# Reordering the last own-row blocks, the first two heads' scores and the attention gate's Silu in a hybrid attention and convolution step

## The edit

TensorE takes blocks 22 and 23 out of the place ahead of `score(0)`: block 22 (now in bank 2) follows `score(0)` and block 23 (now in bank 5) follows `score(1)`; the first `turn_p` waits until both are taken. The forget sums go ahead of block 19, and the last key turn stands behind block 20. On ScalarE the last `kt_high` goes ahead of the copy of the turned sums, and the attention gate's Silu goes behind head 3's exponential, with a reload of the Exp table. GpSimd takes over the selector `sel` and the own keys' gain (`k_out`) from VectorE. The conv normaliser is inverted and applied earlier on VectorE, ahead of block 18, and the attention gain is folded into the gating of each head pair.

```diff
         LAST = NT - 1
+        GATE_AT = 3
...
         def own_bank(b):
-            return 6 + b if b < 2 else 3 + b % 2
+            return 6 + b if b < 2 else {NOWN - 2: 2, NOWN - 1: SIDE}.get(b, 3 + b % 2)
...
             act.activation(gc[:, :, :], gc[:, :, :], ACT.Silu).then_inc(gates_made, 1)
+            kt_high(LAST)
             act.wait_ge(c_turned, 1)
...
             act.copy(neg_ct[0:2 * NH, 0:512], ps[0:2 * NH, 6, :]).then_inc(c_taken_act, 1)
-            kt_high(LAST)
-            act.wait_ge(block_taken, NOWN)
-            act.activation(ga[:, :, :], ga[:, :, :], ACT.Silu).then_inc(gates_made, 1)
             act.activation(warm[:, :], eps_c[:, :], ACT.Exp)
...
                 p_second(i - 1)
+                if i == GATE_AT:
+                    act.wait_ge(block_taken, NOWN)
+                    act.activation(ga[:, :, :], ga[:, :, :], ACT.Silu).then_inc(gates_made, 1)
+                    act.activation(warm[:, :], eps_c[:, :], ACT.Exp)
                 if i == 5:
...
             pool.wait_ge(chunk_made, 3 * NT)
+            for half in range(2):
+                first_of = sel_s[:, half * QS:P:QUAD].bitcast(F32)
+                ins = pool.tensor_copy(sel[:, half:NH:2, :], first_of.unsqueeze(2).to_broadcast([P, CJ, P]))
+            ins.then_inc(sel_made, 1)
+            pool.wait_ge(k_taken, 2 * NT)
+            pool.tensor_tensor(k_out[:, :].rearrange("p (h d) -> p h d", d=HD), kn[:, LAST % 2, :].rearrange("p (h d) -> p h d", d=HD),
+                               gk_row[:, :].unsqueeze(1).to_broadcast([P, NH, HD]), ALU.mult).then_inc(k_gained, 1)
             pool.memset(att_t[:, :, P:S0], 0.0).then_inc(gaps_zeroed, 1)
...
                                       k_inv[:, t, h0:h1].unsqueeze(2).to_broadcast([P, h1 - h0, HD]), ALU.mult).then_inc(k_taken, 1)
-                if t in (0, OWN):
+                if t == 0:
                     dve.wait_ge(k_taken, 2 * p + 2)
-                    out = k_out if t == OWN else k_fresh
-                    r = P if t == OWN else NS
-                    dve.tensor_tensor(heads(out[:, :]), heads(kn[0:r, p % 2, :]),
-                                      gk_row[0:r, :].unsqueeze(1).to_broadcast([r, NH, HD]), ALU.mult).then_inc(k_gained, 1)
+                    dve.tensor_tensor(heads(k_fresh[:, :]), heads(kn[0:NS, p % 2, :]),
+                                      gk_row[0:NS, :].unsqueeze(1).to_broadcast([NS, NH, HD]), ALU.mult).then_inc(k_gained, 1)
...
             kt_low(LAST - 1)
+            dve.wait_ge(z_rooted, 1)
+            link(dve.reciprocal(z_inv[:, :], z_inv[:, :]))
+            link(dve.tensor_tensor(z[:, :, :], z[:, :, :], z_inv[:, :].unsqueeze(1).to_broadcast([P, CJ, YC]), ALU.mult))
             take_block(18)
             f_close(1)
-            k_sum(LAST)
-            take_block(19)
-            k_norm(LAST)
-            prompt_c_sums()
-            take_block(20)
-            for half in range(2):
-                first_of = sel_s[:, half * QS:P:QUAD].bitcast(F32)
-                ins = dve.tensor_copy(sel[:, half:NH:2, :], first_of.unsqueeze(2).to_broadcast([P, CJ, P]))
-            ins.then_inc(sel_made, 1)
-            take_block(21)
             dve.wait_ge(o_turned, 1)
...
             ins.then_inc(sample_put, 1)
-            dve.wait_ge(z_rooted, 1)
-            link(dve.reciprocal(z_inv[:, :], z_inv[:, :]))
+            k_sum(LAST)
+            prompt_c_sums()
+            take_block(19)
+            k_norm(LAST)
+            take_block(20)
             dve.wait_ge(c_turned, 2)
...
             kt_low(LAST)
-            take_block(22)
+            take_block(21)
             dve.wait_ge(gates_made, 1)
...
                                                op0=ALU.mult, op1=ALU.mult)
-            link(ins)
-            take_block(23)
-            dve.tensor_tensor(z[:, :, :], z[:, :, :], z_inv[:, :].unsqueeze(1).to_broadcast([P, CJ, YC]), ALU.mult).then_inc(z_gated, 1)
+            ins.then_inc(z_gated, 1)
...
                     dve.wait_ge(sample_joined, 1)
-                dve.tensor_tensor(att_g[:, j, :], att_t[:, j, :], ga[:, j, :], ALU.mult).then_inc(att_gated, 1)
+                    dve.wait_ge(gates_made, 2)
+                dve.scalar_tensor_tensor(out=att_g[:, j, :], in0=att_t[:, j, :], scalar=ga_g[:, j:j + 1], in1=ga[:, j, :],
+                                         op0=ALU.mult, op1=ALU.mult).then_inc(att_gated, 1)
...
             top(0)
+            take_block(22)
             scale_p(0)
             top(1)
+            take_block(23)
             p_first(0)
...
                 if i == 2:
-                    dve.wait_ge(gates_made, 2)
-                    for j in range(CJ):
-                        dve.tensor_scalar(ga[:, j, :], ga[:, j, :], ga_g[:, j:j + 1], None, ALU.mult)
                     dve.wait_ge(residual_loaded, 16)
...
                     pe.wait_ge(k_taken, 4)
+                elif b == NOWN - 2:
+                    pe.wait_ge(vf_taken, NT)
+                elif b == NOWN - 1:
+                    pe.wait_ge(kt_low_made, NT)
                 elif b >= 4:
...
             chunk_whole(LAST, 1)
-            own(19)
...
             pe.matmul(ps[:, 6, 2 * P + N_P:2 * P + 2 * N_P], ones_f[:, :], lf[:, 0:PB, :], start=True, stop=True).then_inc(sums_made, 1)
+            own(19)
             own(20)
-            own(21)
             turn_k(LAST)
...
                 m.then_inc(c_turned, 1)
-            own(22)
-            own(23)
+            own(21)
...
                 elif i == 1:
-                    pe.wait_ge(block_taken, NOWN)
+                    pe.wait_ge(block_taken, NOWN - 2)
                 else:
...
                 pe.wait_ge(p_scaled, i + 1)
+                if i == 0:
+                    pe.wait_ge(block_taken, NOWN)
                 for g in range(2):
...
             score(0)
+            own(NOWN - 2)
             score(1)
+            own(NOWN - 1)
             turn_p(0)
...
```

## The program it belongs to

```python
h = rmsnorm(x, norm_g); proj = h @ w_in              # 1024 -> 4104 columns
q, k, v, g_a, f_pre, cb, cc, ch, g_c = split(proj)   # 512 each, f_pre 8
q, k = rmsnorm per head of 64 (q_g, k_g)
logf = log_sigmoid(f_pre + b_f); c = cumsum(logf)
p = softmax(q.k/8 + c_t - c_s, causal); att = p @ v  # 8 heads, 1024 frames
z = cb * conv3(cc * ch)                              # causal, width 3
mix = [rmsnorm(att, att_g) * silu(g_a), rmsnorm(z, conv_g) * silu(g_c)]
out = x + mix @ w_out                                # k, v, logf, last conv rows are returned too
```

## Where the time went without the edit

| | before |
|---|---|
| time, median of 3 (lowest, highest) | 218.04 us (217.99, 218.54) |
| the profiled execution's own time | 219.8 us |
| span of core 7, the slowest in the profile | 218.0 us |
| spans of cores 0 to 6 | 214.6, 215.5, 217.5, 216.1, 216.7, 217.0, 216.5 us |
| TensorE (PE) busy | 207.2 us, 95% |
| VectorE (DVE) busy | 115.7 us, 53% |
| ScalarE (ACT) busy | 96.9 us, 44% |
| GpSimd (POOL) busy | 15.0 us, 7% |
| GpSimd's three additions of 128x140 (line 800), from 139.29 us | 2.25 us |
| end of the last chunk's matmuls on TensorE | 155.7 us |

### Profiler output for the unedited kernel

How to read it: one execution, slowest core, us unless ns; L and a number is a source line. 1 busy time by engine, 2 the same in 40 slices (tenths; PEclk the granted TensorE clock), 3 DMA queues, 4 the chain that set the end, 5 groups by cost and what they waited for, 6 DMA issues and landing times. The chain is left out here.

```text
span 218.0 us, 3882 instructions; the slowest of 8 cores (214.6 to 218.0 us)
## 1 busy us (share of the span) xinstructions
PE 207.2 (95%) x1553; PEld 196.8 (90%) x1553; DVE 115.7 (53%) x279; ACT 96.9 (44%) x179; POOL 15.0 (7%) x33
## 2 busy tenths in 40 slices
PE   8399899999999999999999999999999699999994
PEld 8299799999999999999979999999989478888994
DVE  0472693706546524695640453313499686667442
ACT  2455637534754543531406354528443643444410
POOL 6001500000000000000010000300000000000223
PEclk9878899889999999999999899999999979999999
DMA  5999893997554553135359923293589910000003
GB/s 94 291 285 309 224 339 97 280 286 301 194 192 144 185 165 135 37 159 192 96 180 271 337 84 98 74 347 159 165 227 293 366 28 0 0 3 0 3 0 107
DMA packets 12674, 36.77 MB, mean 169 GB/s; under 512 B 1776, under 2 KB 3952, under 8 KB 12656
## 3 DMA queue, kind: packets, MB, share of 16 engines
q1 hardware_dynamic: 12656, 36.52, 52.4%
HBM read 35.14 MB, written 1.37 MB: 168 GB/s over the span
## 5 line engine op out<-in xcount | busy, mean ns | idle before, releaser
L1202 PE MATMUL ps<-w_hi,xh 128*128 128x320 f32 (+1 forms) x192 | 64.7, 337 | 3.5 <-DVE xh L836 2.9
L1203 PE MATMUL ps<-w_lo,xh 128*128 128x320 f32 (+1 forms) x192 | 62.5, 326 | 0.0
L1204 PE MATMUL ps<-w_hi,xh 128*128 128x320 f32 (+1 forms) x192 | 62.5, 325 | 0.0
L1202 PEld LDWEIGHTS ps<-w_hi,xh 128*128 128x128 f32 x192 | 37.3, 194 | 4.6 <-DVE w_lo L841 4.4
L1204 PEld LDWEIGHTS ps<-w_hi,xh 128*128 128x128 f32 x192 | 37.3, 194 | 0.0
L1203 PEld LDWEIGHTS ps<-w_lo,xh 128*128 128x128 f32 x192 | 37.3, 194 | 0.0
L1243 PE MATMUL ps<-ho,w_raw 128*128 128x140 f32 (+1 forms) x224 | 29.8, 288 | 0.0
L1243 PEld LDWEIGHTS ps<-ho,w_raw 128*128 128x128 f32 x224 | 29.0, 194 | 0.0
L1243 PE MATMUL ps<-ho,ring 128*128 128x140 f32 (+1 forms) x160 | 20.8, 285 | 0.0
L1243 PEld LDWEIGHTS ps<-ho,ring 128*128 128x128 f32 x160 | 20.3, 191 | 0.0
L841 DVE SCALAR_TENSOR_TENSOR w_lo<-w_raw,small_f,w_hi 128x1032 fp32r<-128x1032 f32 (+2 forms) x9 | 10.6, 1173 | 14.9 <-ACT w_hi L542 14.9
(11 more groups left out here) (208 smaller groups left out, 275.1 us busy)
## 6 DMA issues: line engine op xcount, KB each, us to landing
w_raw<-in_w_blocks SPq DMA_DIRECT2D x18, 512.0 KB, 7.0
ring<-in_w_blocks SPq DMA_DIRECT2D x14, 512.0 KB, 5.9
w_raw<-in_w_kvf SPq DMA_DIRECT2D x8, 516.0 KB, 7.4
xt<-in_x_rows SPq DMA_DIRECT2D x8, 512.0 KB, 6.2
outs<-in_w_outs SPq DMA_DIRECT2D x8, 512.0 KB, 10.6
xr<-in_x_tiles SPq DMA_DIRECT2D x6, 512.0 KB, 6.5
xr<-in_x_tiles SPq DMA_DIRECT2D x2, 384.0 KB, 8.6
xo<-in_x_own SPq DMA_DIRECT2D x1, 568.0 KB, 8.8
```

The lines of the kernel that those rows point to most:

```text
L1202: pe.matmul(out, a_hi, b_hi_, start=first, stop=False)
L1203: pe.matmul(out, a_hi, b_lo_, start=False, stop=False)
L1204: return pe.matmul(out, a_lo, b_hi_, start=False, stop=last)
```

## Timing with the edit

The edit saved 0.97% of the run time.

| | before | after |
|---|---|---|
| time, median (lowest, highest) | 218.01 us (217.55, 218.54) | 215.97 us (215.50, 216.04) |
| ratio after to before | | 0.9903, 95% interval 0.9885 to 0.9922 |
| the profiled execution's own time | 219.8 us | 215.98 us |
| span of the slowest core in the profile | 218.0 us (core 7) | 213.8 us (core 0) |

The change saves 2.04 us, by its interval 1.7 to 2.5 us.

What follows compares the result with a forecast made beforehand. TensorE was taken as the busy engine, idle 2.04 us before the first transposes; about 1.4 us of gain remained per core. Core 2, at 217.5 us before, becomes the slowest at 216.1 us; range 214.7 to 217.2 us.

Steps and rivals of the forecast that it cites:

- Blocks 22 and 23 cover head 0's softmax: On TensorE behind heads 0 and 1's scores: two blocks, 3.98 us together, cover head 0's maximum, exponential and scaling.
- about 0.4 us stays ahead of the scores: TensorE before head 0's scores: about 0.4 us idle, because the last key turn and its low half come just ahead.
- 0.4 us ahead of the transposes: TensorE after block 23: about 0.4 us idle, since its copy must be taken before the transposes write its bank.
- the 0.28 us wait in the turning of the forget sums goes: TensorE's turning of the forget sums: its wait of 0.28 us disappears.
- 1.4 us gained on every core: TensorE's 2.04 us idle before the first transposes: what stays of it leaves about 1.4 us gained per core.
- The Silu and the table load hold head 0's exponential: ScalarE before head 0's exponential: attention gate's Silu (0.67 us), then Exp table load (1.28 us), delay it, leaving TensorE idle.
- the two table loads in its new place would be absorbed: Moved Silu with table loads, about 3.4 us: delays head 4's exponential about 1.3 us, less than its transposes' slack.
- The clock: Behind TensorE's gap: core 7's granted clock 0.72 over 6.00 us costs 1.7 us, perhaps won back; core 2 kept 1.00.
- 216.1 us: Whole kernel: forecast time, set by core 2 as the slowest after winning only 1.4 us; faster 0.87.
- core 2's 217.5 us: Core 2 before the change, its clock kept at 1.00 behind the gap: 217.5 us, the forecast's starting point.
- GpSimd as the danger: GpSimd's selector copies: 11 us from 155.7 on, head 0's scores 3 us late, clock idled down; slower 0.05.
- The price of 219 us: Whole kernel if GpSimd's selector copies hold up head 0's scores: 219.0 us; slower 0.05.

## Review

### Why the prediction came close to the time, and where its steps missed

The main cause of the 2.04 us is the gap on TensorE that is gone, with both of its costs: the idle time itself, and the clock that it lowered behind it on about half of the cores. Before, TensorE stood still for 2.04 us while head 0 went through maximum, exponential and scaling; now two weight blocks run there. With only the two blocks put back, the changed kernel took 218.09 us against 218.03 us of the kernel before, the idle time was 2.02 us again, and the clock fell on five of eight cores.

**Blocks 22 and 23 cover head 0's softmax, about 0.4 us stays ahead of the scores and 0.4 us ahead of the transposes, and the 0.28 us wait in the turning of the forget sums goes: right.** The trace after has 0.44 and 0.49 us, and no wait in the turning.

**1.4 us gained on every core: too large, a mis-sized term.** The prediction's own terms, 2.04 + 0.28 - 0.4 - 0.4, add up to 1.5 us and not to 1.4. From the transposes of the sample's output to the first transposes of probabilities the cores took 20.54 us before and 19.49 us after, 1.05 us less; to the end, 64.6 and 63.5 us at a kept clock, 1.1 us less. The idle times of the trace give 2.04 + 0.28 - 0.44 - 0.49 = 1.39 us. But a wait delays the work behind it by more than the idle time that the trace counts, because the records of a block last 2.07 to 2.13 us, while work that does not wait starts 1.87 us after the block's start. After block 21 the scores start 2.51 us after the block's start: 0.64 us lost for the 0.44. Block 23 gives 2.61 - 1.87 = 0.74 us for the 0.49. Before, the two waits cost 0.45 us for 0.28, and 3.73 - 1.54 = 2.19 us for 2.04. That is 1.38 us against 2.64 us, so 1.26 us net. Further, the two blocks ahead of the last key turn now take 4.03 us to its start instead of 3.87 us, which leaves 1.1 us.

**The Silu and the table load hold head 0's exponential: wrong.** The prediction read the chain of waits, which names whoever came last. VectorE and ScalarE of core 7 before:

```profile
168.88 1.22 DVE L1126 TENSOR_REDUCE neg_max<-ps 128x1 f32<-128x1024 f32 x1 [0.32 <-PE ps L1444]
```

```profile
169.93 0.20 ACT L728 ACTIVATE warm<-eps_c 128x1 f32<-128x1 f32 x1
170.15 1.11 ACT L736 ACTIVATE prob<-ps,neg_max 128x1024 f32<-128x1024 f32 x1
```

ScalarE had the Exp table ready at 170.13 us, but VectorE's maximum of head 0, begun at 168.88 us right behind the scores, ended at 170.10 us: two chains, 0.03 us apart. With only the Silu moved out, the kernel took 217.78 us against 218.03 us, within its interval, and the idle time stayed at 2.02 us. The Silu had to move only because block 23, which it waits for, now comes behind head 0's exponential. The prediction also said that the two table loads in its new place would be absorbed; they were: the exponential of head 4 is 1.3 us late and TensorE does not wait.

**The clock: the mechanism right, its share of the whole time probably too small.** Four of eight cores fell to a mean of about 0.71 behind the gap in the profile before and lost 5.79 - 4.21 = 1.58 us (1.7 us was predicted); after, none did. The prediction let core 2, which had kept its clock, set the end, so that its 1.9 us came out as 1.4 us of idle time and 0.5 us from another core becoming the slowest. In the 46 executions of the kernel before that the ratios rest on, the slowest core more often shows the lower clock: its mean over the span was 0.974 to 0.976 in 28 of them, while after the change no core in four executions lay under 0.982. With eight matmuls of no use in the gap, which moved no start of other work, the kernel before took 216.75 us against 217.92 us, by the ratio 0.76 us less (0.2 to 1.3). The predicted 0.5 us lies within that interval, so that it was too small is likely and not shown.

The Trainium skill ("TensorE: Matmul & The Clock Gate", Part 1) names 1.2 GHz for an idle TensorE and 2.4 GHz for a busy one, and says that the number of matmuls that run at the slow clock at a kernel's start differs between runs of the same kernel. No run here looks at a kernel's start. Behind the gap the traces show two levels, score matmuls of 0.63 or 0.39 us, and which cores are hit varies: gaps of 2.02 to 2.05 us hit cores 1, 5, 6 and 7 in the kernel before, 0, 2, 4 and 5 with the Silu alone moved, and 0, 2, 3, 4 and 5 with the blocks put back.

**The cost outside the span: not in the prediction.** The time exceeds the slowest core's span by 1.73 to 1.85 us in the kernel before and by 2.10 to 2.24 us in the changed one, also with the two blocks put back, about 0.37 us more. With only the blocks and the Silu moved it is 1.73 to 1.83 us, so the cost comes from the rest of the change; from which part of it stays open. So the sum of the measured parts is 1.1 us of idle time and 0.76 us of clock, less 0.37 us, 1.5 us of the 2.04. The clock's share would have to be about 1.3 us, the upper end of its interval, to close it; that this is so is not shown.

**That 216.1 us came so close to 215.97 us is in part luck.** An idle term too large by 0.3 us, a clock term probably too small and a cost left out nearly cancel. Besides, the prediction took a span for a time: core 2's 217.5 us were a span, the time was 1.8 us longer, and they came from an execution of 219.8 us, 1.8 us above the median. These two cancel as well.

**The rest of the change wins nothing alone and is still needed.** With the two blocks put back, the rest of the change left the time where it was (218.09 us against 218.03 us). With only the two blocks and the Silu moved, the kernel took 220.23 us against 217.73 us: the blocks had also covered VectorE's last key half, and the scores waited 2.66 us for it. The earlier key turn and VectorE's shorter list cut that wait to 0.44 us. Which of its parts does how much was not tried.

**GpSimd as the danger: far off.** The price of 219 us supposed 11 us for the selector, scaled by the column from three additions of 128x140; GpSimd took 1.17 us for both halves (154.20 to 155.37 us), 7 us before the scores. Scaling by the column was the error: an addition of 140 columns had taken 0.48 to 0.99 us, a half of the selector, 512 columns, took 0.61 us. It does not lie in the number of inputs, since the multiplication of 128x512, with two, took only 1.10 us. GpSimd on core 0 after, and VectorE's rows for the same work on core 7 before (the multiplication of the own keys is listed under `k_sq`):

```profile
154.20 1.17 POOL L812 CAST sel<-sel_s 128x512 fp32r<-128x512 f32 x2 [14.17 <-PE ps L1207]
158.33 1.10 POOL L815 TENSOR_TENSOR k_sq<-kn,small_f 128x512 f32<-128x512 f32 x1 [2.96 <-DVE kn L876]
```

```profile
158.93 0.69 DVE L873 TENSOR_TENSOR k_sq<-kn,small_f 128x512 f32<-128x512 f32 x1
161.55 0.75 DVE L1099 CAST sel<-sel_s 128x512 fp32r<-128x512 f32 x2
```

The Trainium skill ("GPSIMD Engine Reference", 4.1 Engine selection) sets two-input elementwise work about twice as slow as on VectorE and one-input work at about line rate. The measured ratio is 1.6 for both, 1.17 us against 0.75 us for the copy and 1.10 us against 0.69 us for the multiplication, so the copy is slower and the multiplication faster than that.

### What to carry to other kernels

Where the first head's softmax leaves TensorE idle, as here, put independent TensorE work behind that head's scores; look first at what that work covered in its old place, and bring those results forward too. Where the chain of waits names one engine, see when the other inputs of the same instruction were ready: a second chain 0.03 us shorter leaves nothing to win. A gap on TensorE can lower the clock behind it (here 1.6 us lost behind a gap of 2.0 us, on the cores that were hit), so price it by cores at either clock. And compare times with times: a span leaves out what comes before the first instruction and after the last, here 1.7 to 2.2 us, and a change can move that too.

### What the runs showed of the hardware that was not expected

- Gaps of 2.02 to 2.05 us lowered the clock behind them on four of eight cores in two profiles and on five in a third, for a loss of 1.6 us each; idle times of 0.44 and 0.49 us did on none of eight.
- Matmuls of no use can be worth their place: eight of them in the gap took 0.35% off the time (0.1 to 0.6%). Sixteen, which put off the transposes by 1.4 us, left it at 218.01 us, no difference that can be measured.
- A 128x128 matmul in f32 shows as two records, and in a row took 0.24 to 0.25 us (2.00 us for eight, 3.79 us for sixteen).
- The time outside the slowest core's span is no constant: 1.73 to 1.85 us in the kernel before, 2.10 to 2.24 us in the changed one.
